# A wider first tile of 496 columns, meta columns left out of merge and feed forward, and fewer weight slots

## The edit

The first tile has 496 columns (16 meta and 480 others), the other eight 452. In tile 0, merge, output projection, second norm, feed forward and last norm work on columns 16 to 495. There are 14 slots instead of 18; units of tile 0 ahead of WG16 may also use 7 slots that lie in the third x buffer, whose first x load moves behind them. The down projection takes the first two output blocks together, their last six terms behind the others.

```diff
-NTM = 460
-SIZES = [456] * 7 + [460] * 2
+NTF = 496
+NTM = 452
+SIZES = [NTF] + [452] * 8
-NSLOT = 18
+NEXTRA = 7
+NSLOT = 14
...
+        HBLK = [FA.alloc(8 * (NTM if i else NTF)) for i in range(NH)]
...
-        SLOT = [Buf(wr_t, ("wr", i), i * UW, UW) for i in range(NSLOT)]
+        SLOT = [Buf(wr_t, ("wr", i), i * UW, UW) for i in range(NSLOT)] + [Half(HBLK[2], i * UW, UW) for i in range(NEXTRA)]
...
-        free_slots = list(range(NSLOT))
+        free_slots = list(range(NSLOT + NEXTRA))
+
+        def usable(key):
+            return free_slots if key[0] == 0 and UIDX[key[1]] < UIDX["WG16"] else [k for k in free_slots if k < NSLOT]
...
-                        s = free_slots.pop(0)
+                        s = usable(key)[0]
+                        free_slots.remove(s)
...
+            if t == NH - 1:
+                yield Gate(("act", 0, 15))
             yield from load_x(t)
...
         def s_merge(t):
-            nt = SIZES[t]
+            nt, lo = SIZES[t], NMETA if t == 0 else 0
...
-                yield mm(b1, [(t, f"WGB{j}")], U, nt)
+                yield mm(b1, [(t, f"WGB{j}")], U, nt, c0=lo)
...
         def s_ffn(t):
-            nt = SIZES[t]
+            nt, lo = SIZES[t], NMETA if t == 0 else 0
...
-                yield mm(bg, [(t, f"WG{fc}")], U2, nt)
+                yield mm(bg, [(t, f"WG{fc}")], U2, nt, c0=lo)
...
-                for j in range(8):
-                    b = yield Bank()
-                    k0 = 0
-                    for i, nk in enumerate((8, 8, 6)):
-                        yield Gate(*[("act", t, k) for k in range(k0, k0 + nk)])
-                        yield mm(b, [(t, f"WD{j}{i}")], ACT[k0:k0 + nk], nt, start=(i == 0), stop=(i == 2), c0=c0, c1=c1)
-                        k0 += nk
+                dbank = {}
+                order = [(0, 0), (0, 1), (1, 0), (1, 1), (0, 2), (1, 2)] + [(j, i) for j in range(2, 8) for i in range(3)]
+                for j, i in order:
+                    if i == 0:
+                        dbank[j] = yield Bank()
+                    b, k0, nk = dbank[j], 8 * i, (8, 8, 6)[i]
+                    yield Gate(*[("act", t, k) for k in range(k0, k0 + nk)])
+                    yield mm(b, [(t, f"WD{j}{i}")], ACT[k0:k0 + nk], nt, start=(i == 0), stop=(i == 2), c0=c0, c1=c1)
+                    if i < 2:
+                        continue
```

More of the change, by code:

```diff
@@ L255, in build_nc @@
     outT = nc.dram_tensor("outT", [D, SEQ], F32, kind="ExternalOutput").ap()
-    FSZ = 24912
-    BSZ = 38030
+    FSZ = 26008
+    BSZ = 39696
     from contextlib import ExitStack
@@ L267, in build_nc @@
         semnames += [f"y{i}" for i in range(8)] + ["e00", "e04", "e10", "e14"]
-        semnames += [f"{c}{i}" for c in "wvb" for i in range(NSLOT)]
+        semnames += [f"{c}{i}" for c in "wvb" for i in range(NSLOT + NEXTRA)]
         sems = {n: es.enter_context(nc.semaphore("s_" + n)) for n in semnames}
@@ L280, in build_nc @@
         NH = 3
-        H = [[FA.alloc(NTM) for _ in range(8)] for _ in range(NH)]
-        HALL = [Buf(fa_t, None, h[0].off, 8 * NTM) for h in H]
+        HBLK = [FA.alloc(8 * (NTM if i else NTF)) for i in range(NH)]
+        H = [[b.sub(k * (b.n // 8), b.n // 8) for k in range(8)] for b in HBLK]
+        HALL = [Buf(fa_t, None, h[0].off, 8 * h[0].n) for h in H]
+        QW = 256 + 3 * (NTF // 4)
         CF = FA.alloc(C_TOT)
@@ L291, in build_nc @@
         for i in range(HSN):
-            blk = FA.alloc(4 * NTM)
-            HS.append(dict(blk=blk, qs=blk.sub(0, NTM), th=blk.sub(NTM, NTM), en=blk.sub(2 * NTM, NTM), eb=blk.sub(3 * NTM, NTM),
-                           QI=BA.alloc(128 + 474), Kb=BA.alloc(NTM)))
+            blk = FA.alloc(4 * NTF)
+            HS.append(dict(blk=blk, qs=blk.sub(0, NTF), th=blk.sub(NTF, NTF), en=blk.sub(2 * NTF, NTF), eb=blk.sub(3 * NTF, NTF),
+                           QI=BA.alloc(QW), Kb=BA.alloc(NTF)))
         KA = [BA.alloc(4 * 256) for _ in range(2)]
@@ L297, in build_nc @@
         GTB = [HS[2]["en"], HS[2]["eb"]]
[L298 to L301, removed]
+        THG = [FA.alloc(NTF) for _ in range(3)]
+        XPW = 16 + NTF
+        OSB = [FA.alloc(NTF) for _ in range(2)]
+        RS = [FA.alloc(NTF) for _ in range(2)]
         XP, SA, SB = (HS[2]["blk"].sub(i * XPW, XPW) for i in range(3))
-        SG = [FA.alloc(NTM) for _ in range(2)]
-        RSTD = [FA.alloc(NTM) for _ in range(3)]
+        SG = [FA.alloc(NTF) for _ in range(2)]
+        RSTD = [FA.alloc(NTF) for _ in range(3)]
         HALO = FA.alloc(64)
@@ L308, in build_nc @@
         DPREV = [FA.alloc(1) for _ in range(8)]
-        U = [BA.alloc(NTM) for _ in range(8)]
-        U2 = [BA.alloc(NTM) for _ in range(8)]
-        ACT = [BA.alloc(NTM) for _ in range(NFC)]
+        U = [BA.alloc(NTF) for _ in range(8)]
+        U2 = [BA.alloc(NTF) for _ in range(8)]
+        ACT = [BA.alloc(NTF) for _ in range(NFC)]
         VB = BA.alloc(4 * 1024)
         V = VB.sub(0, 4096)
[L315 to L318, removed]
+        MIX = [Half(HS[0]["blk"], j * NTF, NTF) for j in range(8)]
+        GOB = BA.alloc(8 * NTF)
+        GO = [GOB.sub(j * NTF, NTF) for j in range(8)]
+        YP = [BA.alloc(NTF) for _ in range(4)]
         POOLED = YP
         S123 = [BA.alloc(3 * 128) for _ in range(2)]
-        SQ = [BA.alloc(NTM) for _ in range(4)]
-        SQA, SQB = FA.alloc(NTM), FA.alloc(NTM)
+        SQ = [BA.alloc(NTF) for _ in range(4)]
+        SQA, SQB = FA.alloc(NTF), FA.alloc(NTF)
         SBF = [[BA.alloc(128) for _ in range(8)] for _ in range(2)]
         ONESB = BA.alloc(128)
-        RM = {456: BA.alloc(456), 460: BA.alloc(460)}
-        SLOT = [Buf(wr_t, ("wr", i), i * UW, UW) for i in range(NSLOT)]
+        RM = {n: (ACT[NFC - 1] if n == NTF and n not in SIZES[1:] else BA.alloc(n)) for n in sorted(set(SIZES))}
+        SLOT = [Buf(wr_t, ("wr", i), i * UW, UW) for i in range(NSLOT)] + [Half(HBLK[2], i * UW, UW) for i in range(NEXTRA)]
         build_nc.mem = (FA.pos, BA.pos, 212832 - FA.pos * 4 - BA.pos * 2 - NSLOT * UW * 2)
-        free_slots = list(range(NSLOT))
+        free_slots = list(range(NSLOT + NEXTRA))
+        def usable(key):
+            return free_slots if key[0] == 0 and UIDX[key[1]] < UIDX["WG16"] else [k for k in free_slots if k < NSLOT]
         loaded = {}
@@ L341, in early @@
             nload[0] += 1
-            return [b.rg(0, SIZES[0]) for b in H[0]] if PRE < nload[0] <= NSLOT else []
+            return [b.rg(0, SIZES[0]) for b in H[0]] if PRE < nload[0] <= NSLOT + NEXTRA else []
         nissue = [0]
@@ L399, in advance @@
                     need = sum(1 for k in it.units if k not in loaded)
-                    return need <= len(free_slots)
+                    return need == 0 or need <= len(usable(it.units[-1]))
                 if isinstance(it, Gate):
@@ L525, in prologue @@
             for i in range(HSN):
-                g_(lambda e, i=i: e.memset(HS[i]["QI"].ap(128, 602), 0.0), [HS[i]["QI"].rg(128, 602)], dur=0.3)
-            for n, c in ((456, 114), (460, 115)):
-                g_(lambda e, n=n: e.memset(RM[n].ap(), 1.0), [RM[n].rg()], dur=0.3)
+                g_(lambda e, i=i: e.memset(HS[i]["QI"].ap(128, QW), 0.0), [HS[i]["QI"].rg(128, QW)], dur=0.3)
+            for n, c in [(n, n // 4) for n in sorted(set(SIZES))]:
+                g_(lambda e, n=n: e.memset(RM[n].ap(0, n), 1.0), [RM[n].rg(0, n)], dur=0.3)
                 for i in range(4):
@@ L565, in load_x @@
                 return
-            yield Op("sp", lambda e: e.dma_start(out=dst, in_=src), [], [b.rg() for b in H[s]], 0.4, hold=(t >= NH),
+            yield Op("sp", lambda e: e.dma_start(out=dst, in_=src), [], [b.rg() for b in H[s]], 0.4, hold=(t >= NH - 1),
                      dma=dict(sem=f"x{s}", inc=16, dma=True, xfer=4.7, lat=6.0, aft=[V.rg()] if t < NH else []), flags=[("x", t)])
@@ L730, in s_head @@
             QI = s["QI"]
-            qq = QI.sub(128, 474)
+            qq = QI.sub(128, QW - 128)
             s_in, s_out = SBF[t % 2][h], SBF[(t + 1) % 2][h]
@@ L764, in s_head @@
                       [s["th"].rg(0, nt), LBV.rg()], [s["eb"].rg(0, nt)], tset="L", dur=0.77)
-            yield dve(lambda e: e.tensor_tensor_scan(out=s["eb"].ap(0, nt), data0=RM[nt].ap(), data1=s["eb"].ap(0, nt), initial=0.0, op0=ALU.mult, op1=ALU.add),
-                      [s["eb"].rg(0, nt), RM[nt].rg()], [s["eb"].rg(0, nt)], dur=1.0)
+            yield dve(lambda e: e.tensor_tensor_scan(out=s["eb"].ap(0, nt), data0=RM[nt].ap(0, nt), data1=s["eb"].ap(0, nt), initial=0.0, op0=ALU.mult, op1=ALU.add),
+                      [s["eb"].rg(0, nt), RM[nt].rg(0, nt)], [s["eb"].rg(0, nt)], dur=1.0)
             yield act(lambda e: e.activation(out=s["en"].ap(0, nt), in_=s["eb"].ap(0, nt), func=AF.Exp, scale=-1.0, bias=LNC.ap(h, h + 1)),
@@ L846, in s_merge @@
                 b1 = yield Bank()
-                yield mm(b1, [(t, f"WGB{j}")], U, nt)
+                yield mm(b1, [(t, f"WGB{j}")], U, nt, c0=lo)
                 b2 = yield Bank()
```

(55 more changed lines are left out.)

## What the kernel has to compute

```python
def reference(x, meta_tokens, ...):          # x (8, 4096, 1024) float32
    h = concat([meta, x], axis=1)            # 16 meta tokens in front: 4112 tokens
    u = rmsnorm(h, norm_mix_g)
    q, f, i, og, xp, ga, gb = split(u @ w_in)
    o = hgrn2_mixer(q, f, i, lb)             # 8 heads, a recurrence over the tokens
    ya = (rmsnorm_per_head(o) * sigmoid(og)) @ w_br_hgrn
    yb = pool_mixer(xp, ...) @ w_br_pool     # trailing means over 2, 4, 8, 16 tokens
    h = h + (sigmoid(ga) * ya + sigmoid(gb) * yb) @ w_out
    u = rmsnorm(h, norm_ffn_g)               # from here on each token by itself
    h = h + (silu(u @ w_gate) * (u @ w_up)) @ w_down     # 1024 -> 2816 -> 1024
    return rmsnorm(h, final_norm_g)[:, 16:]  # the meta tokens are dropped
```

## Baseline

| what | value |
|---|---|
| median of 3 runs | 2168.37 us (2167.31 to 2170.85) |
| profiled execution: time, span of the slowest core | 2170.29 us, 2168.7 us |
| spans of the 8 cores | 2158.5 to 2168.7 us |
| PE (TensorE) busy | 2088.9 us, 96% |
| DVE, ACT, POOL busy | 1001.8, 1007.0, 574.0 us |
| HBM read, written | 385.94 MB, 53.08 MB |

### Profiler output for the unedited kernel

The page is one execution under the profiler, slowest core; times in us unless marked ns, Lnnn a source line. Parts: engine busy times, 40 slices in busy tenths (PEclk is TensorE's granted clock), DMA queues, the critical chain, the costliest instruction groups (busy, mean ns, idle before and its releaser), DMA issues.

```text
span 2168.7 us, 38075 instructions; the slowest of 8 cores (2158.5 to 2168.7 us)
## 1 busy us (share of the span) xinstructions
PE 2088.9 (96%) x11476; PEld 1106.8 (51%) x11476; DVE 1001.8 (46%) x1756; ACT 1007.0 (46%) x1492; POOL 574.0 (26%) x671
## 2 busy tenths in 40 slices
PE   6777998999999999999999999999999999999997
PEld 3432554555555555555555555555555555554447
DVE  4644453447534742474246523662357235732223
ACT  4832763258415742464247623662358324731111
POOL 3121120001105251423243143314332414223300
PEclk9988999999999999999999999999999999999999
DMA  9999999887565666557555755575557555565577
GB/s 202 211 198 249 217 223 238 228 213 221 147 183 154 186 190 177 158 156 225 170 151 170 223 162 159 168 222 162 166 164 199 180 173 158 165 175 174 169 197 191
DMA packets 232789, 405.24 MB, mean 187 GB/s; under 512 B 24208, under 2 KB 66704, under 8 KB 232592
## 3 DMA queue, kind: packets, MB, share of 16 engines
q1 hardware_dynamic: 210080, 364.62, 57.6%
q0 software_dynamic: 20880, 36.32, 11.7%
q10 hardware_dynamic: 1632, 1.88, 0.4%
HBM read 385.94 MB, written 53.08 MB: 202 GB/s over the span
## 4 chain that ended last, share of the span: by engine, by line
PE 84%; DMA 12%; SPq 1%; issue 1%; DVE 1%; ACT 1%; POOL 0%; DVEq 0%; POOLq 0%; ACTq 0%
PE psa L496 75%; DMA wsc<-wr 6%; DMA wr<-wpk 5%; PE psa L661 5%; DMA wr<-wsc 1%; PE psa L782 1%; SPq L364 1%; PE psa L796 1%; PE psa L815 1%; PE psa L816 1%; PE psa L831 0%; DMA fa<-xT 0%; PE psa L620 0%; PE psa L601 0%; DVE ba L630 0%
## 5 line engine op out<-in xcount | busy, mean ns | idle before, releaser
L496 PE MATMUL psa<-ba,wr 128*128 128x456 bf16 (+2 forms) x8960 | 1776.7, 354 | 19.8 <-DVE ba L546 6.6
L496 PEld LDWEIGHTS psa<-ba,wr 128*128 128x128 bf16 x8960 | 868.1, 98 | 830.2 <-issue 40.6
L906 DVE TENSOR_TENSOR ba<-psa,fa 128x456 bf16<-128x456 f32 (+1 forms) x198 | 124.5, 631 | 250.8 <-PE psa L496 213.0
L905 ACT ACTIVATE fa<-psa 128x456 f32<-128x456 f32 (+1 forms) x198 | 107.1, 551 | 217.1 <-PE psa L496 185.1
L589 POOL TENSOR_TENSOR fa<-fa 128x456 f32<-128x456 f32 (+1 forms) x160 | 158.0, 996 | 161.8 <-DMA fa<-xT 76.9
L773 POOL TENSOR_TENSOR ba<-fa 128x456 bf16<-128x456 f32 (+1 forms) x48 | 61.1, 1272 | 480.7 <-ACT fa L756 257.9
L363 POOL DMA_DIRECT2D wr<-wpk x145 | 76.8, 535 | 373.8 <-DMA wsc<-wr 180.6
L661 PE MATMUL psa<-wr,ba 128*114 128x512 bf16 (+1 forms) x576 | 136.6, 384 | 3.0 <-DMA wr<-wpk 3.0
L765 DVE TENSOR_TENSOR_SCAN fa<-ba,fa 128x456 f32<-128x456 bf16 (+1 forms) x72 | 83.4, 1159 | 120.1 <-ACT fa L763 120.0
L866 POOL TENSOR_TENSOR fa<-fa 128x456 bf16<-128x456 f32 (+1 forms) x48 | 55.3, 1152 | 289.2 <-DVE fa L863 289.2
L863 DVE SCALAR_TENSOR_TENSOR fa<-fa,psa 128x456 f32<-128x456 f32 (+1 forms) x72 | 45.3, 629 | 165.9 <-PE psa L496 165.9
(11 more groups left out here) (84 smaller groups left out, 1767.2 us busy)
## 6 DMA issues: line engine op xcount, KB each, us to landing
wr<-wsc SPq DMA_DIRECT2D x1040, 256.0 KB, 3.0
wr<-wpk POOLq DMA_DIRECT2D x128, 256.0 KB, 14.3
wsc<-wr SPq DMA_DIRECT2D x128, 256.0 KB, 18.3
wr<-wsc SPq DMA_DIRECT2D x72, 192.0 KB, 2.8
fa<-xT SPq DMA_DIRECT2D x6, 1824.0 KB, 13.9
outT<-fa SPq DMA_DIRECT2D x6, 1824.0 KB, 11.0
wr<-wsc SPq DMA_DIRECT2D x72, 128.0 KB, 2.3
fa<-xT SPq DMA_DIRECT2D x2, 1840.0 KB, 13.2
```

The lines of the kernel that those rows point to most:

```text
L496: last = e.matmul(ps[bank][:, 0:c1 - c0], lhsT=sl[0].ap(i * 128, (i + 1) * 128), rhs=s_.ap(c0, c1), start=(start and i == 0), stop=(stop a ...
L905: yield act(lambda e: e.activation(out=sg.ap(0, nt), in_=ps[bg][:, 0:nt], func=AF.Silu), [PS(bg)], [sg.rg(0, nt)], tset="S", banks=[bg])
L906: yield dve(lambda e: e.tensor_tensor(out=ACT[fc].ap(0, nt), in0=ps[bu][:, 0:nt], in1=sg.ap(0, nt), op=ALU.mult), [PS(bu), sg.rg(0, nt)], ...
```

## A guess before measuring

The prediction took TensorE as the bound from about 352 us and the DMA engines before that. About 14 us gained by moving columns, less 4 us for slots and 1 us at the end, made 9 us less: 2159 us, 2149 to 2176.

## On the chip

Change in run time: -0.55%.

The changed kernel takes 2156.79 us (median of 4, 2152.77 to 2158.22) against 2167.86 us before: a ratio of 0.9945, 95% interval 0.993 to 0.996, or 11 us less. Executions in which the cores of one die ran at a lower clock are left out, here and in the experiments. The prediction said 2159 us. The time is right; the sum behind it is not.

What follows compares the result with a forecast made beforehand.

Steps and rivals of the forecast that it cites:

- The DMA engines set the pace until about 241 us: First pass: tile 0's added columns before 241 us disappear in idle time; about half of the feed forward's 5 us behind is paid.
- Forty columns fewer in the later tiles are worth 17 to 18 us: Tiles 1 to 8: 40 fewer columns, about 0.42 ns per matmul, about 1,070 matmuls per tile, save 17 to 18 us.
- Their net worth is about 14 us: Whole kernel: the moved columns leave about 14 us of gain after what tile 0 has to pay.
- Fewer slots cost 4 us, and the steady stretch does not notice them: From WG16 on, 14 slots instead of 18 cost 4 us; later loads land in about 3 us against some 20 of look-ahead.
- The end, with halved down projections, costs 1 us more: Halved down projection at the end, with a DMA share up to 1.10: 1 us taken off the gain.
- The new order of the down projection is neutral: Down projection: reordering two down groups should neither gain nor cost time.
- Dropping the 16 meta columns saves their price: Tile 0's merge and feed forward: with 16 meta columns dropped, only 24 columns are added (about 816 matmuls, 8 us).

## Looking back

### Why the prediction was right on the time and wrong on its sum

The kernel became 0.55% faster (ratio 0.9945), and the main cause that the runs isolate was not in the prediction: **the wider first tile moved the bf16 buffers from a distance of 920 bytes to 992, and the matmuls that read them follow each other faster.** With the addresses alone changed, the inputs' buffers 928 bytes apart and from a multiple of 16, and the same matmuls in the same order, the kernel took 0.9947 of the time before, as much as the whole change. In the steady stretch the spacing of matmuls of 456 columns fell from 193.6 to 192.5 ns (55.36 and 55.05 us over 286). The columns moved to the first tile, the main cause in the prediction, nearly cancel: the changed kernel is 67 matmuls, about 12 us, behind at 400 us, and from 810 to 2100 us they bring back about 13 us.

The Trainium skill, TensorE: Matmul & The Clock Gate, section "Wait — 56ns, not 53.3ns?", gives the spacing of back-to-back matmuls as columns over 2.4 GHz plus about 2.5 ns. By that, as an estimate, 456 columns take 192.5 ns and 452 take 190.8, which is what the traces show with the buffers at the new distances (55.05 us over 286; 51.52 over 270). The 193.6 ns before lie 1.1 ns above it.

- *The DMA engines set the pace until about 241 us, so tile 0's extra columns ahead of that (4 of 12 us, and a part of the feed forward's 8) cost nothing, and half of the 5 us behind it.* This step failed. The changed kernel was 67 matmuls behind at 400 us, about 12 us, which is the price of the added columns. TensorE's idle time up to then hardly moved (66.6 us before, 65.1 after). Transfers were the main part of the chain of work that ended last in the kernel before (64% up to 420 us), but with the wide tile they are 23% of it, and matmuls 57%; with the old tile sizes and the slots of the change they are 70%. And even before, only 12.0 of TensorE's 44.7 us of waits from 25 to 352 us ended with a transfer (after: 3.4 of 43.2). Nearly all the others ended with products of VectorE and ScalarE; that wider matmuls delay these in turn, and so find no free time, is argued from the rows. POOL's waits for write-backs fell from 172.2 to 57.8 us (38.0 and 19.8), but it waited for matmuls instead, and the loads came no sooner (73.3 MB moved by 352 us, 76.4 before). TensorE's granted clock from 0 to 400 us fell from 0.94 to 0.91; what that cost by itself is not shown (with the addresses alone changed, on another chip, it was 0.92). The same Trainium skill page says in "What's actually happening" that the clock is throttled by default and activity releases it; the trace agrees: from 25 to 241 us, where the granted clock was 0.81 to 0.94, TensorE was idle for 17 to 22% of the time, and from 241 to 300 us, with no idle time, it was 1.00.
- *Forty columns fewer in the later tiles are worth 17 to 18 us.* Right. From 810 to 2100 us the changed kernel does 111 matmuls more; the buffer distance alone gives 40 of them, the columns 71, about 13 us for 5.6 of the eight tiles.
- *Their net worth is about 14 us* (17 to 18 less half of 5 is nearer 15). Not borne out. Against the kernel before, the 13 us of the later tiles meet 12 us in the first pass. Going from the old tile sizes to the new with the rest of the change kept does bring 12 us (0.9999 to 0.9945), but about 6 of them are idle time from 810 to 2100 us that neither the kernel before nor the changed one has. A first tile of 464 columns and eight of 456 took 0.9976, so 32 of the columns are worth about 7 us net there. TensorE's busy time is nearly the same with the old and the new sizes (2077.5 and 2079.1 us); the idle time, 97.5 us against 77.5, is of different chips, and how much of it the sizes make is not shown.
- *Fewer slots cost 4 us, and the steady stretch does not notice them.* No cost was seen. At the old tile sizes 17 slots instead of 14 gave 1.0003 against 0.9999, and 18 slots without the third x buffer 0.9998. In the changed kernel TensorE is full from 810 to 2100 us.
- *The end, with halved down projections, costs 1 us more.* It did not: behind 2100 us TensorE was idle for 9.3 us instead of 12.8. Which part of the change brought this was not tried by itself.
- *The new order of the down projection is neutral.* Right: with the new buffer distance it took 0.9947 without and 0.9952 with the new order.
- *Dropping the 16 meta columns saves their price.* Wrong at the old tile sizes: leaving them out, with 18 slots, took the kernel from 0.9952 to 0.9998. TensorE had 8.1 us less to do and was idle 14.8 us longer, half before 400 us, where it had done 1675 matmuls instead of 1673, and about 6 us in later tiles, in waits for VectorE's products ahead of the down projection. The program is built by a scheduler that works with estimated times, and shorter operations in tile 0 gave another order after it (the read-out of tile 1's down projection began at 693.1 us instead of 609.8). That this order makes the later idle time is argued from the rows, not tried by itself. In the changed kernel the stretches from 810 us on are full, and keeping the columns took 0.9964 there, about 4 us more, with overlapping intervals.

So the prediction came within 3 us by luck, because two misses met: an unseen gain of about 11.5 us from the addresses, and a first pass that cost some 12 us where 6.5 had been allowed for it (half of 5, and 4 for the slots). What the parts are worth depends on the order in which they are added, since each changes the built order; the sums above hold for the order told here. What remains open is why some starts of the moving operand are slower, and how much of the first pass's time is the lower clock's.

### What to carry to other kernels

When a change alters a buffer's size, look at where the neighbouring buffers now start: compare the spacing of equal matmuls in both traces (a long row of the chain divided by its count) before crediting the gain to the work that moved. Before filling idle time, look at what the engine itself waits for in it: a DMA share above 1, and a chain made of transfers, did not mean that more columns would run in it for nothing. Count matmuls done by a point in time, with their widths in mind, rather than busy share: busy time stayed the same here while 67 matmuls fell behind. And expect a kernel whose order is built by a scheduler to give or take ten microseconds when any duration changes, so that part of a change has to be run alone before it is called free.

### What the runs showed of the hardware

TensorE's spacing depended on where the moving operand starts. Each matmul's time to the next, sorted by its operand's address in the built program, in the stretch after 420 us: before, 456 columns took about 191.7 ns when the operand starts 4 bytes past a multiple of 16, and about 195.4 ns at 12 bytes past. The mean of the two is the 193.6 ns of the chain. With the buffers 464 elements (928 bytes) apart they took about 192.5 ns at 0 and at 8, and 460 columns 194.1 ns at 0 and about 197 ns at 8. At 452 columns, in the changed kernel, all starts that occur (0 and 8) took 190.8 ns. Half-width matmuls of 230 columns showed hardly a difference (98.2 to 98.6 ns at all starts). Why some starts cost some 4 ns more than others is not shown.
